# Products of constants in TensorE's idle gaps of the routing chain

## The chip, the cores and the metric

One core of a Trainium2 chip runs the whole program once. The metric is the device time of that execution in microseconds (us), as the median of several runs. TensorE (PE in the rows) multiplies matrices, its weight loads are shown as PEld; VectorE is DVE, ScalarE is ACT, GpSimd is POOL, and SyncE (SP) issues most of the transfers.

## What is computed

The reference is two transformer stacks one behind the other on 512 tokens of 1024 features. The change lies in the second stack, whose two layers end in a mixture of 32 experts. For each layer, cut to what matters:

```
xt = layer_norm(x + mixer(x))                       # 512 x 1024
g_prob = softmax(xt @ w_rg + b_rg)                  # 4 groups
grp = argmax(g_prob);  g_w = g_prob[grp]
e_logits = (xt @ w_re + b_re)[group grp]            # 8 experts in the group
top_v, top_i = top_k(e_logits, 2)
gate = softmax(top_v) * g_w
y[token] = sum over its 2 experts of gate * ((silu(x @ w1[e]) * (x @ w3[e])) @ w2[e])
```

The kernel gives each expert the list of its tokens, gathers their rows, multiplies them with the expert's weights and adds the results into the tokens' rows.

## The kernel before

The program is a list of stages. Each stage has one method per engine, and every engine runs its own methods in the order of the stages; signals (semaphores, `wait_ge` and `then_inc` in the code) hold them together. Nothing reorders the work of an engine: what stands first in the code of the method `pe` is done first by TensorE.

The change is in the stage `OutRoute`, which exists once per layer. It multiplies the mixer's output with the output weights, normalises the four blocks of 128 tokens, and then routes:

- **Logits.** `pe_blocks` ends with the turning of token block 3 (`pe_turn`, L3048) and its logits (`pe_logits`, 8 products with 36 columns in plain float32, L190). That is the last work of TensorE ahead of the method's own lines.
- **Choice.** VectorE (`route`) picks the group and the two experts of each token and writes `ohs`, the choices as zeros and ones (L3212). TensorE waits for it.
- **Ranks and counts.** `pe` multiplies `ohs` by a triangle of ones (L3061, L3064: the rank of a token in its expert's list, bank 0) and by ones (L3067: the counts, bank 2).
- **Lists.** VectorE (`lists`) turns ranks into two selection tiles (L3227, L3228 and two at L3230), and GpSimd (`pool`) builds what is to be sorted: tokens and gates, the last of it at L3253. TensorE waits for both and multiplies them, 8 products with 96 columns (L3073, bank 1).
- **Gather.** VectorE makes integers of the lists (L3238, L3239), and GpSimd gathers the rows of experts 0 and 1 by them (L3261).

The stage `Overflow` follows. Each engine reads the size of the longest list (L3518) and jumps over a loop that is only run for lists longer than 128.

The stage `Experts` begins on TensorE with the turning of the gathered rows (`pe_turn`, 8 products, L3343) and then takes the experts in order: 48 products of 128x512 in fp32r for the two first matrices of an expert, 24 for the third (all L190). ScalarE and VectorE split each piece of weights in a high and a low half beside that (L3408, L3463), four pieces ahead at most. The weights of an expert are three loads of 2 MB into six slots; SyncE issues a load when the slot is free (L352), and the loads from expert 1 on wait for the first gather.

The tiles that the change uses: `K.bank[3]` is a bank of PSUM that held the turned block 3 of the tokens (ScalarE has copied it out before that block's logits can start) and that `Experts.pe_turn` writes next; `K.ident` is the 128x128 identity and `K.hm` an array of masks, both float32 constants in SBUF.

Of the kernel before, what the change touches and what calls it, by code (L numbers as in the profile page):

```python
# [171 lines left out]
def bc(ap, axis, n):  # L172
    a = ap.unsqueeze(axis)
    sh = list(a.shape)
    sh[axis] = n
    return a.broadcast_to(sh)
# [248 lines left out]
class Stage:  # L425
# [9 lines left out]
    def pe(self, pe):  # L435
        pass
# [27 lines left out]
class Setup(Stage):  # L464
# [11 lines left out]
    def pe(self, pe):  # L476
        pe.wait_ge("d_x", "x")
# [33 lines left out]
class Turn(Stage):  # L511
# [17 lines left out]
    def pe_unit(self, pe, u):  # L529
        t, half = divmod(u, 2)  # L530
        src = self.src(t)
        if self.ready:
            pe.wait_ge(*self.ready(t))
        if u >= 4:
            pe.wait_ge("nx_lo", self.name, u - 4)
        for k in range(4):
            c = 128 * (4 * half + k)
            r = pe.e.transpose(self.ps(u)[:, k, :], src[:, c:c + 128], self.K.ident)  # L538
        r.then_inc(*self.S["nx_turn"](self.name, u))
# [2386 lines left out]
class OutRoute(Out):  # L2926
# [129 lines left out]
    def pe(self, pe):  # L3056
        K, S, l = self.K, self.S, self.l
        super().pe(pe)
        pe.wait_ge("rt_v", l, "ohs")
        bank, ohs = K.bank[0], self.ohs  # L3060
        pe.e.matmul(bank[:, 0:128], self.ustr, ohs, start=True, stop=False, skip_group_check=True)  # L3061
        for t in range(3):
            o = bank[:, 32 * t + 32:128].rearrange("p (t n) -> p t n", n=32)
            r = pe.e.matmul(o, self.ones, bc(ohs[:, 32 * t:32 * t + 32], 1, 3 - t), start=False, stop=t == 2,  # L3064
                            skip_group_check=True)
        r.then_inc(*S["rt_p"](l, "rank"))
        pe.e.matmul(K.bank[2][:, 0:128], self.ones, ohs, start=True, stop=True,  # L3067
                    skip_group_check=True).then_inc(*S["rt_p"](l, "counts"))
        pe.wait_ge("rt_g", l, "values")
        for k in range(2):  # L3070
            pe.wait_ge("rt_v", l, "os", k)
            for t in range(4):
                r = pe.e.matmul(K.bank[1][:, 0:96], self.OS[:, k, t, :], self.OV[:, k, t, :], start=k == 0 and t == 0,  # L3073
                                stop=k == 1 and t == 3)
        r.then_inc(*S["rt_p"](l, "lists"))

# [738 lines left out]
```

## Time and profile before

| | us |
|---|---|
| median of three runs | 3544.28 (3543.85 to 3545.45) |
| the profiled execution's own time | 3524.18 |
| its span, first to last instruction | 3522.9 |
| first routing chain, last logits to first expert product | 1929.19 to 1950.70 |
| second routing chain, the same | 2873.20 to 2894.19 |
| the experts of the first layer, from there to the last scatter | some 600 |
| the experts of the second layer | some 600 |

The profile is of one execution, which took 20.1 us less than the median of the runs. TensorE is busy for 93% of the span, at a mean granted clock of 0.960 of its full 2.4 GHz. In the rows, times are from the start of the span. A row of the view in order of time has the start, the length, the engine, the line, the tile written and the tiles read, shapes, the count, and in brackets how long the engine stood idle before it and for what. "mem" stands for plain float32 operands, "r" for fp32r; a plain float32 product leaves two records where an fp32r product leaves one.

### The profile page before, as it was taken

What the parts mean: (1) busy time and instruction counts of PE and PEld (TensorE: products, weight loads), DVE (VectorE), ACT (ScalarE), POOL (GpSimd) and SP (SyncE); (2) the same over time, 40 slices, a digit from 0 to 9 for tenths busy, and PEclk for the clock granted to TensorE, in tenths of its full rate; (3) what the DMA queues carried; (4) which work ended last, traced back from release to release, by engine and by line L of the source; (5) the groups of instructions that cost most, each with busy time, mean ns of one, the idle gap of its engine ahead of it and who ended that gap; (6) DMA issues with size and microseconds to landing.
All of it is one profiled execution on the core that took longest, in us unless ns stands there. A gap on an engine that the chain in (4) does not pass through costs nothing.

```text
span 3522.9 us, 42167 instructions
## 1 busy us (share of the span) xinstructions
PE 3264.1 (93%) x16658; PEld 2713.3 (77%) x16659; DVE 2231.0 (63%) x3430; ACT 1797.1 (51%) x2683; POOL 372.3 (11%) x327
## 2 busy tenths in 40 slices
PE   8889899999989999999998899999879889999995
PEld 6789777877778877878767778888667868888784
DVE  5755443435854443333576888899753769988896
ACT  4333342333332342333463688888632638888784
POOL 1101000000100000000041111111100101111110
PEclk9988999999989999999999999999989989999998
DMA  4210122221120122222203799988713248899984
GB/s 140 73 57 1 49 95 94 91 80 62 61 80 1 49 72 96 96 76 81 96 1 111 310 367 360 360 354 352 302 68 120 74 175 333 356 358 362 365 356 181
DMA packets 135162, 590.91 MB, mean 168 GB/s; under 512 B 29744, under 2 KB 35632, under 8 KB 110256
## 3 DMA queue, kind: packets, MB, share of 16 engines
q1 hardware_dynamic: 115664, 569.85, 41.9%
q0 software_dynamic: 19296, 18.30, 2.2%
q8 instruction: 135, 2.21, 0.2%
q14 instruction: 67, 0.55, 0.0%
HBM read 594.34 MB, written 44.04 MB: 181 GB/s over the span
## 4 chain that ended last, share of the span: by engine, by line
PE 35%; DMA 6%; DVE 5%; ACT 3%; issue 1%; SPq 0%; POOL 0%; DVEq 0%; ACTq 0%; POOLq 0%
PE ps L190 31%; DMA mem<-in_w_up 5%; PE ps L3343 1%; ACT r L3408 1%; DVE r L3463 1%; PE ps L3384 1%; PE ps L2446 0%; DMA mem<-in_w_gate 0%; DVE mem L2562 0%; ACT mem L3433 0%; DVE r L2874 0%; DVE r L2696 0%; ACT mem L2505 0%; DVE mem L2891 0%; ACT r L2841 0%
## 5 line engine op out<-in xcount | busy, mean ns | idle before, releaser
L190 PE MATMUL ps<-r,r 128*128 128x512 f32 (+4 forms) x11048 | 2594.1, 393 | 64.4 <-DVE r L2076 23.1
L190 PEld LDWEIGHTS ps<-r,r 128*128 128x128 f32 x11048 | 2045.5, 190 | 533.4 <-issue 61.4
L3463 DVE TENSOR_TENSOR r<-mem,r 128x1024 fp32r<-128x1024 f32 x768 | 902.4, 1220 | 129.2 <-ACT r L3408 122.6
L3408 ACT ACTIVATE r<-mem 128x1024 fp32r<-128x1024 f32 x768 | 788.4, 1061 | 218.3 <-PE ps L190 144.2
L693 ACT ACTIVATE r<-mem 128x512 fp32r<-128x512 f32 (+3 forms) x518 | 340.3, 664 | 906.6 <-PE ps L190 900.2
L728 DVE TENSOR_TENSOR r<-mem,r 128x512 fp32r<-128x512 f32 (+1 forms) x256 | 174.8, 688 | 421.5 <-ACT r L693 420.1
L730 DVE SCALAR_TENSOR_TENSOR r<-mem,r 128x512 fp32r<-128x512 f32 (+3 forms) x262 | 183.4, 716 | 279.5 <-ACT r L693 277.9
L3321 POOL DMA_INDIRECT xa<-mem,memu x64 | 102.5, 1602 | 958.6 <-ACT mem L3433 943.7
L3261 POOL DMA_INDIRECT mem<-xd,memu x64 | 98.6, 1541 | 60.1 <-PE ps L3343 35.8
L1667 PE MATMUL ps<-mem 128*128 128x65 f32 x800 | 99.8, 282 | 0.0
L1667 PEld LDWEIGHTS ps<-mem 128*128 128x128 f32 x800 | 96.7, 199 | 0.0
L1875 DVE RECIPROCAL mem<-ps 128x4 f32<-128x4 f32 x40 | 7.3, 182 | 132.8 <-PE ps L1667 132.6
L1793 ACT ACTIVATE mem<-ps 128x512 f32<-128x512 f32 (+1 forms) x96 | 46.6, 525 | 87.3 <-PE ps L1655 87.0
L3433 ACT ACTIVATE mem<-ps,mem 128x512 f32<-128x512 f32 x128 | 80.7, 686 | 12.6 <-PE ps L190 12.6
L3469 DVE TENSOR_TENSOR r<-ps,r 128x512 fp32r<-128x512 f32 x128 | 82.1, 681 | 3.9 <-ACT r L3413 3.9
L538 PE MATMUL ps<-mem 128*128 128x128 f32 x288 | 43.7, 301 | 43.8 <-DVE mem L3696 19.9
L3343 PEld LDWEIGHTS ps<-mem 128*128 128x128 f32 x512 | 68.1, 192 | 17.2 <-issue 12.1
L3343 PE MATMUL ps<-mem 128*128 128x128 f32 x512 | 69.0, 279 | 11.8 <-DMA mem<-xd,memu 11.8
L538 PEld LDWEIGHTS ps<-mem 128*128 128x128 f32 x288 | 35.6, 154 | 52.2 <-issue 28.4
L3413 ACT ACTIVATE r<-ps 128x512 fp32r<-128x512 f32 x128 | 68.6, 586 | 11.2 <-PE ps L3343 11.2
L1862 DVE TENSOR_REDUCE mem<-ps 128x1 f32<-128x512 f32 (+3 forms) x160 | 67.4, 480 | 6.7 <-PE ps L1625 6.4
L1652 PE MATMUL ps<-r,r 128*128 128x512 f32 (+3 forms) x160 | 65.6, 410 | 4.2 <-ACT r L1780 4.1
(393 smaller groups left out, 2819.1 us busy)
## 6 DMA issues: line engine op xcount, KB each, us to landing
mem<-in_w_up SPq DMA_DIRECT2D x80, 2048.0 KB, 18.2
mem<-in_w_down SPq DMA_DIRECT2D x80, 2048.0 KB, 7.9
mem<-in_w_gate SPq DMA_DIRECT2D x64, 2048.0 KB, 13.2
mem<-in_w_in SPq DMA_DIRECT2D x10, 2048.0 KB, 7.9
mem<-in_odd_w_qkv SPq DMA_DIRECT2D x6, 2048.0 KB, 8.5
mem<-in_w_o SPq DMA_DIRECT2D x4, 2048.0 KB, 10.6
mem<-in_rel SPq DMA_DIRECT2D x16, 512.0 KB, 3.3
mem<-in_even_w_in SPq DMA_DIRECT2D x3, 2048.0 KB, 8.0
```

The source lines that it names most:

```text
L190: r = e.matmul(out, a, b, start=start and i == 0, stop=stop and i == n - 1, skip_group_check=skip)
L693: act.e.activation(wh, w, ACT.Copy, scale=scale).then_inc(*self.S["dn_hi"](self.p0 + i))
L728: r = dve.e.tensor_tensor(wl, w, wh.bitcast(F32), SUB)
L730: r = dve.e.scalar_tensor_tensor(wl, w, job.gain[:, kk:kk + 1], wh.bitcast(F32), MUL, SUB)
L1667: r = pe.e.matmul(self.result(n)[:, 65 * t:65 * t + 65], src[:, c:c + 128], self.F.V[:, j, slot, :], start=j == 0, stop=j == t)
L3261: pool.e.indirect_dma_start(self.XG[e % 2], None, self.K.xd[:, :], bass.IndirectOffsetOnAxis(self.IDX[:, 1, e:e + 1], 0), bounds_check=S - ...
L3321: pool.e.indirect_dma_start(self.K.xa[:, :], bass.IndirectOffsetOnAxis(self.R.IDX[:, 1, e:e + 1], 0), self.YY[e % 2], None, bounds_check=S ...
L3343: r = pe.e.transpose(self.turned(half)[:, k, :], self.XG[e % 2][:, 4 * half + k::8], self.K.ident)
L3408: act.e.activation(wh, w, ACT.Copy).then_inc(*self.S["ex_wh"](self.l, e, i))
L3433: act.e.activation(self.YY[e % 2][:, 512 * n:512 * n + 512], self.K.bank[6 + n][:, :], ACT.Copy, scale=self.R.GT[:, e:e + 1]).then_inc(*se ...
L3463: dve.e.tensor_tensor(wl, w, wh.bitcast(F32), SUB).then_inc(*self.S["ex_wl"](self.l, e, i))
L3469: dve.e.tensor_tensor(self.XL[e % 2][:, k, :], self.turned(half), self.XH[e % 2][:, k, :].bitcast(F32), SUB).then_inc(*self.S["ex_xl"](sel ...
```

## The change

In `OutRoute.pe`, three calls of a new function are added: four products behind the logits (ahead of the wait for `ohs`), two behind the counts (ahead of the wait for what GpSimd builds), five behind the lists. Each product multiplies the identity by 512 columns of the masks into bank 3, in plain float32. It waits for nothing, signals nothing, and nothing reads it. Both layers have it: 22 products in all.

```diff
@@ class OutRoute @@
     def pe(self, pe):
         K, S, l = self.K, self.S, self.l
         super().pe(pe)
+        self.pe_busy(pe, 4)
         pe.wait_ge("rt_v", l, "ohs")
...
         pe.e.matmul(K.bank[2][:, 0:128], self.ones, ohs, start=True, stop=True,
                     skip_group_check=True).then_inc(*S["rt_p"](l, "counts"))
+        self.pe_busy(pe, 2)
         pe.wait_ge("rt_g", l, "values")
...
         r.then_inc(*S["rt_p"](l, "lists"))
+        self.pe_busy(pe, 5)
+
+    def pe_busy(self, pe, n):
+
+        for _ in range(n):
+            pe.e.matmul(self.K.bank[3][:, :], self.K.ident, self.K.hm[:, 0:4, :], start=True, stop=True)
```

On TensorE, from the logits to the lists of the first layer, the rows stood like this (`mem 128x36` are the logits, the 128x96 row with x8 the lists):

```order
L3048 MATMUL ps<-mem 128x128 x8
L190 MATMUL ps<-mem 128x36 x8
L3061 MATMUL ps<-r_128_146,r_128_149 128x128
L3064 MATMUL ps<-r_128_146,r_128_150 128x96
L3064 MATMUL ps<-r_128_146,r_128_150 128x64
L3064 MATMUL ps<-r_128_146,r_128_150 128x32
L3067 MATMUL ps<-r_128_146,r_128_150 128x128
L3073 MATMUL ps<-r_768_148,r_1024_147 128x96 x8
```

Now the same place reads (L3083 is the added product; the lines behind it are those of before, six to eight further down):

```order
L190 MATMUL ps<-mem 128x36 x8
L3083 MATMUL ps<-mem 128x512 x4
L3062 MATMUL ps<-r_128_146,r_128_149 128x128
L3065 MATMUL ps<-r_128_146,r_128_150 128x96
L3065 MATMUL ps<-r_128_146,r_128_150 128x64
L3065 MATMUL ps<-r_128_146,r_128_150 128x32
L3068 MATMUL ps<-r_128_146,r_128_150 128x128
L3083 MATMUL ps<-mem 128x512 x2
L3075 MATMUL ps<-r_768_148,r_1024_147 128x96 x8
```

Four products now stand between the logits and the ranks, and two between the counts and the lists; ranks and lists come after them on their engine.

On TensorE behind the lists, ahead of the jump over `Overflow`, before:

```order
L3073 MATMUL ps<-r_768_148,r_1024_147 128x96 x8
L3518 TENSOR_LOAD memu
L145 COMPARE_AND_BRANCH
...
L145 UNCONDITIONAL_BRANCH
L3343 MATMUL ps<-mem 128x128 x8
L190 MATMUL ps<-r_1024_156,r_1024_151 128x512
```

And now:

```order
L3075 MATMUL ps<-r_768_148,r_1024_147 128x96 x8
L3083 MATMUL ps<-mem 128x512 x5
L3526 TENSOR_LOAD memu
L145 COMPARE_AND_BRANCH
...
L145 UNCONDITIONAL_BRANCH
L3351 MATMUL ps<-mem 128x128 x8
L190 MATMUL ps<-r_1024_156,r_1024_151 128x512
```

Five products stand ahead of the jump and of the turning of expert 0's rows. On the other engines nothing is added or moved.

## Rows read from the trace of the kernel before

**Rows 1.** The page's head.

```profile
span 3522.9 us, 42167 instructions
```

**Rows 2.** Chain of waits in the first routing chain: start us, us, what.

```profile
1939.92 1.96 PE ps L3073 x8
...
1943.18 4.71 DMA mem<-xd,memu
...
1948.02 1.10 PE ps L3343 x4
```

**Rows 3.** Stretches: busy us of PE, PEld, DVE, ACT, POOL; granted clock, DMA share, GB/s.

```profile
1925.00:1931.00 6.00, 5.20 (x44) 4.84 (x43) 5.51 (x13) 2.57 (x4) 0.00 (x0) 1.00 0.45 178
1931.00:1954.80 23.80, 9.51 (x33) 7.78 (x33) 15.85 (x53) 6.57 (x9) 6.82 (x7) 0.50 0.42 153
1954.90:1963.00 8.10, 8.10 (x37) 6.52 (x36) 4.75 (x4) 6.02 (x6) 0.00 (x0) 1.00 1.01 425
...
2876.50:2900.30 23.80, 11.33 (x35) 9.34 (x36) 15.68 (x47) 7.16 (x10) 7.70 (x7) 0.50 0.45 170
```

**Rows 4.** In order of time, all engines, the first routing chain.

```profile
1929.19 2.00 PE L190 MATMUL ps<-mem 128*128 128x36 f32 x16 [0.80 <-ACT mem L3085]
...
1935.67 0.29 DVE L3212 TENSOR_TENSOR r<-mem 128x128 fp32r<-128x128 f32 x1
...
1936.01 0.48 PE L3061 MATMUL ps<-r,r 128*128 128x128 f32 x1 [4.82 <-DVE r L3212]
...
1936.29 0.76 PE L3064 MATMUL ps<-r,r 128*128 128x96 f32 x3
...
1936.88 0.45 PE L3067 MATMUL ps<-r,r 128*128 128x128 f32 x1
...
1937.49 0.41 DVE L3227 TENSOR_TENSOR mem<-mem,ps 128x256 f32<-128x256 f32 x1
...
1938.39 2.02 DVE L3230 TENSOR_TENSOR r<-mem 128x512 fp32r<-128x512 f32 x2
...
1939.92 1.94 PE L3073 MATMUL ps<-r,r 128*128 128x96 f32 x8 [2.58 <-POOL r L3253]
...
1948.02 1.94 PE L3343 MATMUL ps<-mem 128*128 128x128 f32 x8 [6.15 <-DMA mem<-xd,memu]
...
1950.70 13.34 PE L190 MATMUL ps<-r,r 128*128 128x512 f32 x48 [0.74 <-DVE r L3469]
```

**Rows 5.** In order of time, TensorE, the second routing chain.

```profile
2873.20 1.98 PE L190 MATMUL ps<-mem 128*128 128x36 f32 x16 [0.80 <-ACT mem L3085]
...
2883.93 1.95 PE L3073 MATMUL ps<-r,r 128*128 128x96 f32 x8 [2.58 <-POOL r L3253]
2891.51 1.94 PE L3343 MATMUL ps<-mem 128*128 128x128 f32 x8 [5.63 <-DMA mem<-xd,memu]
2894.19 14.22 PE L190 MATMUL ps<-r,r 128*128 128x512 f32 x48 [0.74 <-DVE r L3469]
```

**Rows 6.** In order of time, TensorE: wide plain float32 products at full clock.

```profile
317.61 1.99 PE L1701 MATMUL ps<-mem 128*128 128x256 f32 x8 [0.15 <-DVE mem L1862]
319.25 0.58 PE L1652 MATMUL ps<-r,r 128*128 128x512 f32 x1
```

**Rows 7.** Chain of waits, a later expert: start us, us, what.

```profile
1984.83 0.47 PE ps L3384 x4
1985.31 11.14 PE ps L190 x48
```

**Rows 8.** Waits in the first layer's experts: total us, times, longest; last SyncE's queue.

```profile
ACT r L3408 <- DMA mem<-in_w_up: 14.3, 11, 1.9
ACT r L3408 <- DMA mem<-in_w_gate: 14.1, 7, 2.9
...
SPq L352 <- PE ps L190: 540.8, 33, 20.5
```

**Rows 9.** Line L3518 on TensorE's queue: count, durations, first and last start.

```profile
L3518 PEldq TENSOR_LOAD <-memu x2: 308/396/484, 1941.1 to 2885.2; - x2
```

## The prediction

> **What bounds the kernel now.** I read the page's head first: the span is 3522.9 us [rows 1] and TensorE is at work nearly all of it, so a change that only adds work to TensorE can gain only where TensorE waits or runs slowly. The chain of waits then shows that in the routing chain the end is set by a file of short steps: the lists' products, 1.96 us, the gather of expert 0's rows, 4.71 us, the first half of their turning, 1.10 us [rows 2], then expert 0's products. The view of stretches shows the clock there: 1.00 up to 1931.0, 0.50 from there to 1954.8, 1.00 again; and in the second chain 0.50 from 2876.5 to 2900.3 [rows 3]. So 23.8 us of each chain run at the lower of the two levels, 1.2 GHz in place of 2.4. TensorE is in use for only 9.51 and 11.33 us of them [rows 3]. Only the steps that the chain of waits passes through can give time back: lists, turning, and the first of expert 0's products.
>
> The order of time shows the three gaps that are filled. Logits end at 1929.19 + 2.00 = 1931.19 and the ranks start at 1936.01: 4.82 us. Counts end at 1936.88 + 0.45 = 1937.33 and the lists start at 1939.92: 2.59 us. Lists end at 1941.86 and the turning starts at 1948.02: 6.15 us [rows 4]; in the second chain 5.63 us [rows 5].
>
> **What a product costs.** None of this shape is in the trace. The nearest rows are the wide plain float32 products: eight records of 256 columns, which are four products, start at 317.61, and the next line starts at 319.25 [rows 6]: 1.64 / 4 = 0.41 us each at full clock. Twice the columns make 0.82 us, and 1.64 us at half clock. So the fillings cost 3.3, 1.6 and 4.1 us at full clock, 6.6, 3.3 and 8.2 at half. At full clock all three fit in their gaps, with 1.5, 1.0 and 2.0 us (second chain 1.5) to spare; at half clock none does. What hides them is the wait for VectorE, GpSimd and the gather; what they cost without that cover is the third rival.
>
> **First gap.** In the second chain the clock fell 1.2 us after the logits (they end at 2873.20 + 1.98 = 2875.18 [rows 5], the clock falls about 2876.4), so the four products start at full clock and end about 2878.5. In the first it fell at 1931.0 [rows 3], while the logits still ran. There the products start at half clock. How soon dense products bring it back I take from expert 0: they start at 1950.70 and the clock is up at about 1954.9, 4.2 us; in the second chain 2894.19 and 2900.4, 6.2 us [rows 3 to 5]. With 4.2 us, 2.6 products are done at 1935.4, and the other 1.4 end at 1936.6, 0.6 late for the ranks. The ranks then run at full clock, and VectorE takes them only at 1937.49, while they were done at 1936.29 + 0.76 = 1937.05 [rows 4]: 0.44 us of slack, and half of their 1.04 us saved. So I put this gap at nothing. With 6.2 us the products end about 1937.6 and ranks at 1938.1, which takes 0.6 us of the next gain.
>
> **Lists.** At half clock the eight products take 1.94 us, 0.24 each [rows 4]. At full clock a narrow product takes about 2.00 / 16 = 0.125, from the logits. But the second four need the second of VectorE's two selection tiles, ready at 1938.39 + 2.02 = 1940.41 [rows 4]. So the end moves from 1941.86 to about 1940.41 + 0.5 + 0.1 = 1941.05: 0.8 us, not the full half of 1.94. The gather and the loads of weights behind it start that much earlier. Two chains: 1.6 us. The jump over the loop costs nothing more: TensorE's queue reads the length at 1941.1 [rows 9], with the lists' products still running, so it doesn't stand behind products that are under way.
>
> **Turning.** Four such products take 1.10 us in the chain at half clock [rows 2], 0.47 at full [rows 7]: 0.6 us a chain if the clock holds, 1.2 in both.
>
> **Expert 0.** Its 48 products take 13.34 and 14.22 us [rows 4, 5], those of a later expert 11.14 [rows 7]: 2.2 and 3.1, together 5.3 us, if the clock is up from their start and stays up.
>
> **Does it hold?** The five products end about 1941.05 + 4.1 = 1945.15. The rows land 0.8 earlier, about 1947.2, and expert 0 starts about 1949.6. Between lie some 4.4 us with nothing but eight narrow products. That the clock fell 1.2 us after such narrow work in one chain and before its end in the other [rows 3 to 5] speaks against its surviving every time; if it falls, the way back takes 4.2 to 6.2 us again, at half speed, and much of this term is lost. I take half of the terms that hang on it: 0.5 x (1.2 + 5.3) = 3.3 us.
>
> The Trainium skill says of transposes ("TensorE: Matmul & The Clock Gate", Part 4: PE-mode transpose) that they don't count as work for the clock as products do. Here the clock did fall around work of that kind, narrow products and turning, so the trace leans the same way; it is the ground of rival two.
>
> **Sum.** 1.6 + 3.3 = 4.9 us. The profiled execution's 3524.18 us would become 3519.3. That execution lies 20.1 us under the median of the runs; nothing in its rows says where the other executions lose those, so I carry the gain over unchanged: 3544.28 - 4.9 = 3539.4 us, 0.14% less. A measurement of this kernel tells about 0.2% (7.1 us) from no change, so this is inside it. In its own case the time lies between 3537.5 and 3542.
>
> **Rivals.**
> One: the clock stays up through every gap. Then all terms count: 1.6 + 1.2 + 5.3 = 8.1 us, 3536.2 us. For it: each gap left is under 2 us before the turning, and the clock fell only after low work. Against it: the 4.4 us ahead of expert 0. 17%.
> Two: the clock is up for the lists but down again before expert 0 in both chains, and the way back is as long as before: 1.6 us, 3542.7 us. 17%.
> Three, slower: plain float32 products of an identity don't lift the clock. Then the four take 6.6 us, to 1937.75, ranks end at 1938.8 and counts at 1939.1, the two behind them run to 1942.4, and the lists end at 1944.3, 2.4 us late. The five take 8.2 us, to 1952.5, where the rows would be there at 1948.02 + 2.4 = 1950.4: 2.1 us more, in the second chain 2.6. Together 4.5 + 5.0 = 9.5 us: 3553.8 us. It decides from the point at which the four products end later than 1936.5, past the slack of 0.44 us. Against it: in the first chain 1.64 us a product leaves no pause at all, and unbroken work brought the clock back both times at expert 0. 6%.
> Four: the experts are paced by their weights, not by TensorE. For it: ScalarE waited 11 times for one matrix and 7 times for another, 28 us together, and the runs are longer than the profile. Against it: the loads' own queue waited 540.8 us for TensorE to free a slot [rows 8], so an earlier expert 0 frees slots earlier. If it holds, only the earlier first gather counts, 1.6 us: 3542.7 us. 15%.
>
> **How the numbers follow.** The forecast has 42%, the rivals 17, 17, 6 and 15%, and 3% is left for waits for weights that fall otherwise, by some us to either side. Faster by over 0.2% is a time under 3537.2: rival one, 17%. Slower by over 0.2% is one over 3551.4: rival three, 6%. The rest, 77%, is within. The range goes from rival one less the runs' own spread, 3535.5, past rivals two and four to 3546, which holds a chain that loses a us or two; it leaves out rival three.
>
> **What would show it.** In the changed kernel's trace: added products of 0.82 us start to start where the clock is 1.00; the clock 1.00 from at latest 1936 to the lists, in both chains; lists ending 0.8 us earlier against the choice tile (L3212), the gather starting as much earlier; expert 0's 48 products between 11.1 and 13 us. Added products still running when `ohs` is ready, or behind a landed gather, would show rival three; a clock of 0.50 when expert 0 starts, with over 13 us for its 48, rival two; a faster expert 0 with ScalarE waiting longer for weights soon after, rival four. I would be wrong altogether if the time moved by more than 10 us, which nothing here can do.

## The result, and the profile after

| | median, us | lowest to highest | runs |
|---|---|---|---|
| before | 3543.61 | 3535.66 to 3545.66 | 20 |
| after | 3532.64 | 3516.95 to 3544.29 | 20 |

The ratio is 0.9971, 95% interval 0.996 to 0.9982: faster by 10.3 us, between 6.4 and 14.2. The forecast was 3539.4 us, 4.9 us faster, with a range from 3535.5 to 3546. The time fell out of it at the low end.

The page of the kernel after, its head:

```profile
span 3531.8 us, 42255 instructions
```

The span went up from 3522.9 us [rows 1], while the median went down. So the two spans can't be compared with each other. In the order of time the last logits of the first chain start at 1941.22 us; they started at 1929.19 [rows 4]. These 12.0 us were lost ahead of the chain, in code that the change doesn't touch. What the change did has to be read within each chain.

After, TensorE in order of time, first chain and then second: start us, us, engine, line, tiles, shapes, count, and in brackets the idle time ahead and what ended it. The rows at L190 with 36 columns are the logits, L3083 is the added product, L3075 the lists, L3351 the turning; a product of 512 columns makes two records.

```profile
1941.22 1.97 PE L190 MATMUL ps<-mem 128*128 128x36 f32 x16 [0.80 <-ACT mem L3093]
1943.03 5.38 PE L3083 MATMUL ps<-mem 128*128 128x512 f32 x8
...
1948.74 1.93 PE L3083 MATMUL ps<-mem 128*128 128x512 f32 x4
1951.95 1.20 PE L3075 MATMUL ps<-r,r 128*128 128x96 f32 x8 [1.27 <-POOL r L3261]
1952.98 6.22 PE L3083 MATMUL ps<-mem 128*128 128x512 f32 x10
1959.62 1.13 PE L3351 MATMUL ps<-mem 128*128 128x128 f32 x8 [0.42 <-DMA mem<-xd,memu]
1961.90 11.42 PE L190 MATMUL ps<-r,r 128*128 128x512 f32 x48 [1.15 <-DVE r L3477]
...
2885.33 3.53 PE L190 MATMUL ps<-mem 128*128 128x36 f32 x16 [0.80 <-ACT mem L3093]
...
2897.26 1.20 PE L3075 MATMUL ps<-r,r 128*128 128x96 f32 x8 [0.84 <-POOL r L3261]
2898.30 4.52 PE L3083 MATMUL ps<-mem 128*128 128x512 f32 x10
2903.22 1.13 PE L3351 MATMUL ps<-mem 128*128 128x128 f32 x8 [0.41 <-DMA mem<-xd,memu]
2905.50 11.41 PE L190 MATMUL ps<-r,r 128*128 128x512 f32 x48 [1.15 <-DVE r L3477]
```

Lists take 1.20 us where they took 1.94, the turning 1.13 for 1.94, expert 0's 48 products 11.42 and 11.41 for 13.34 and 14.22 [rows 4, 5]. The gap ahead of the turning, 6.15 and 5.63 us, is down to 0.42 and 0.41.

After, stretches of time: busy us of PE, PEld, DVE, ACT, POOL; granted clock, DMA share, GB/s:

```profile
1943.70:1947.00 3.30, 3.30 (x6) 1.36 (x5) 2.98 (x22) 0.22 (x1) 0.00 (x0) 0.53 0.80 318
1947.00:1953.80 6.80, 5.53 (x23) 3.10 (x22) 6.10 (x21) 0.20 (x1) 2.79 (x4) 0.99 0.00 1
1953.80:1957.00 3.20, 3.20 (x5) 1.29 (x4) 2.17 (x3) 3.15 (x4) 2.24 (x2) 0.50 0.17 33
1957.00:1961.90 4.90, 3.33 (x14) 1.61 (x13) 3.32 (x5) 1.83 (x3) 0.42 (x2) 0.99 0.56 156
1961.90:1973.40 11.50, 11.50 (x51) 9.39 (x52) 5.44 (x5) 7.07 (x7) 0.64 (x1) 1.00 0.99 416
...
2892.30:2905.50 13.20, 10.80 (x41) 5.61 (x39) 11.58 (x27) 5.19 (x7) 5.25 (x7) 1.00 0.17 40
2905.50:2917.00 11.50, 11.50 (x51) 9.39 (x52) 5.45 (x5) 7.08 (x7) 0.63 (x1) 1.00 1.00 421
```

In place of 23.8 us at 0.50 [rows 3], the first chain has two dips: one right behind the logits, one right behind the lists. Each time the clock comes back while the added products run. In the second chain it fell ahead of the logits, which take 3.53 us where they took 1.98 [rows 5], and is back at 1.00 by 2892.30. In both chains expert 0 starts at 1.00.

After, the chain of waits in the first chain (start us, us, what):

```profile
1951.95 1.21 PE ps L3075 x8
...
1954.46 5.03 DMA mem<-xd,memu
...
1959.62 0.70 PE ps L3351 x4
```

Against [rows 2] the lists give 0.75 us, the turning 0.40; the gather, 5.03 us for 4.71, takes 0.32 back.

### The profile page after: what moved, and what is told of

Same layout as the page of the kernel before. It is cut to its first block, busy times and chain, and to the rows that moved or that the text cites. A ratio compares the mean times of both kernels' runs of the same rounds, so it can differ in the third digit from the quotient of the medians.

```text
span 3531.8 us, 42255 instructions
## 1 busy us (share of the span) xinstructions
PE 3297.4 (93%) x16702; PEld 2734.1 (77%) x16703; DVE 2232.0 (63%) x3430; ACT 1796.0 (51%) x2683; POOL 369.4 (10%) x327
## 4 chain that ended last, share of the span: by engine, by line
PE 36%; DMA 6%; DVE 5%; ACT 3%; issue 1%; SPq 0%; POOL 0%; DVEq 0%; ACTq 0%; POOLq 0%
PE ps L190 32%; DMA mem<-in_w_up 4%; PE ps L3351 1%; DMA mem<-in_w_gate 1%; DVE r L3471 1%; PE ps L3392 1%; ACT r L3416 1%; PE ps L2446 0%; DVE mem L2562 0%; DVE r L2874 0%; ACT mem L2505 0%; DVE r L2696 0%; ACT mem L3441 0%; DVE mem L2891 0%; ACT r L2841 0%
## 5 line engine op out<-in xcount | busy, mean ns | idle before, releaser
L190 PE MATMUL ps<-r,r 128*128 128x512 f32 (+4 forms) x11048 | 2594.7, 394 | 67.0 <-DVE r L2076 23.1
L190 PEld LDWEIGHTS ps<-r,r 128*128 128x128 f32 x11048 | 2047.8, 190 | 534.5 <-issue 64.0
L538 PE MATMUL ps<-mem 128*128 128x128 f32 x288 | 44.0, 304 | 43.2 <-DVE mem L3704 19.6
L538 PEld LDWEIGHTS ps<-mem 128*128 128x128 f32 x288 | 36.4, 156 | 51.3 <-issue 28.1
L3351 PEld LDWEIGHTS ps<-mem 128*128 128x128 f32 x512 | 66.9, 191 | 7.5 <-issue 2.4
L1622 PE MATMUL ps<-r,r 128*128 128x512 f32 (+3 forms) x160 | 63.0, 440 | 8.0 <-DVE r L1849 3.2
L1652 PE MATMUL ps<-r,r 128*128 128x512 f32 (+3 forms) x160 | 66.4, 415 | 4.2 <-ACT r L1780 4.1
```

What stands on the lines that cost most here:

```text
L190: r = e.matmul(out, a, b, start=start and i == 0, stop=stop and i == n - 1, skip_group_check=skip)
L3351: r = pe.e.transpose(self.turned(half)[:, k, :], self.XG[e % 2][:, 4 * half + k::8], self.K.ident)
```

## A measure that doesn't depend on the rest of the program

For each profile I take the time from the end of the `ohs` tile on VectorE (L3212 before, L3220 after) to the end of expert 0's 48th product. Before it is 1935.67 + 0.29 = 1935.96 to 1964.04, 28.1 us; after 1947.98 to 1973.32, 25.3 us. All profiles of this study, first chain / second chain, in us:

| kernel | idle ahead of turning | clock as expert 0 starts | 48 products | whole |
|---|---|---|---|---|
| before | 6.15 / 5.63 | lost / lost | 13.34 / 14.22 | 28.1 / 28.4 |
| after | 0.42 / 0.41 | held / held | 11.42 / 11.41 | 25.3 / 23.6 |
| e1, e11: after again | 0 to 0.56 | held, four times | 11.41 | 24.7 / 23.6, 25.5 / 23.9 |
| e2: the four alone | 6.35 / 5.67 | lost / lost | 13.66 / 14.21 | 27.8 / 28.4 |
| e3: the five alone | 0.27 / 0 | held / held | 11.43 / 11.43 | 25.8 / 26.2 |
| e4: transposes | 3.61 / 2.45 | lost / lost | 14.15 / 12.97 | 30.7 / 26.7 |
| e5: 4, 2 and 3 | 2.01 / 2.03 | lost / lost | 13.79 / 13.35 | 27.6 / 25.9 |
| e6: 4, 0 and 5 | 0 / 0 | held / held | 11.42 / 11.45 | 25.0 / 26.0 |
| e7: 8, 4 and 10 | 0 / 0 | held / held | 11.43 / 11.43 | 30.8 / 30.8 |
| e8: one more ahead | 0 / 0.28 | held / held | 11.41 / 11.42 | 24.8 / 23.5 |
| e9: before, other gaps | 6.67 / 6.06 | lost / lost | 13.16 / 13.97 | 28.4 / 28.6 |
| e10: after, other gaps | 1.76 / 0.24 | lost / held | 12.95 / 11.41 | 26.5 / 23.5 |
| e12: e10 with 7 in chain one | 0.24 / 0.34 | held / held | 11.42 / 11.42 | 25.2 / 23.6 |

The chains of before and e9, which are the same code, differ by 0.3 and 0.2 us, those of the changed kernel's three profiles by up to 0.8 and 0.3; so much is scatter. The change itself gains 2.8 + 4.8 = 7.6 us in its own profile, 8.3 in e1 and 7.2 in e11.

## The experiments

**The change again (e1, e11).** No edit; two more comparisons of the changed kernel.

> The changed kernel again, for more paired runs and a second trace. Theory A: all that the change does is to hold the clock; then each chain, from the end of the choice tile (VectorE's ohs) to the end of expert 0's first 48 products, is 2.7 to 4.8 us shorter than the 28.1 and 28.5 us of before, the clock is 1.00 when expert 0 starts in both chains, and the median is 7 to 9 us under the kernel before. Theory B: some 3 us more come from outside the two chains; then the chains show 7 to 8 us again but the median is 11 us or more under it.

> The changed kernel once more, on the same chip as the two with the other gaps, so that the three stand against the same runs of the kernel before. By its chains (25.33 and 23.62 us, 24.65 and 23.54 in its two profiles so far, against 28.05 and 28.42) 7.5 to 8.3 us, ratio 0.9977 to 0.998; half of the turning's and expert 0's terms, as forecast, would be 4.9 us, 0.9986. The interval of these rounds is about 0.003 wide and may hold both; the chains of its profile tell them apart.

Measured: ratio 0.9999 (0.9982 to 1.0015) and 0.9968 (0.9946 to 0.999). With the first, 0.9971, the mean of the three is 0.9979, 7.4 us of 3542, close to what the chains show. By the three intervals this mean is open by some 0.001, 3.5 us, so it can't tell 7.6 us from the forecast's 4.9; the chains do. No single comparison settles a gain of this size: one of the three shows none at all, though its chains are 8.3 us shorter.

**The parts alone (e2, e3).**

```diff
 e2:  self.pe_busy(pe, 4)
-     self.pe_busy(pe, 2)
-     self.pe_busy(pe, 5)
 e3:
-     self.pe_busy(pe, 4)
-     self.pe_busy(pe, 2)
      self.pe_busy(pe, 5)
```

> Only the four products behind the logits; the two behind the counts and the five behind the lists are left out. Theory A: the clock is up for ranks and lists (lists end about 0.7 us earlier against ohs), falls in the wait for the gather, and expert 0's 48 products take 13 to 14.5 us as before: 1 to 2 us gained in all. Theory C (once the clock has been up at the lists it also survives the wait for the gather): expert 0's 48 take about 11.4 and the gain is that of the whole change.

> Only the five products behind the lists. Theory A: lists at half clock as before (1.94 us), the five products start at half clock and take 5 to 7 us, so they end within 1 us of the gather's landing; the clock is up when expert 0 starts, its 48 take 11.4 to 12 us: gain 4 to 6 us in all. If the five end after the gather has landed, the turning waits for them and up to 1 us a chain is lost again. Theory C: half clock at expert 0 at least in one chain, gain under 2 us.

Measured: e2 1.0008 (0.9991 to 1.0025), e3 0.9991 (0.9975 to 1.0006); chains 56.2 and 52.0 us together, against 56.5 before. In e2, TensorE in order of time in the first chain:

```profile
1946.11 1.20 PE L3074 MATMUL ps<-r,r 128*128 128x96 f32 x8 [3.04 <-POOL r L3259]
1953.66 1.94 PE L3349 MATMUL ps<-mem 128*128 128x128 f32 x8 [6.35 <-DMA mem<-xd,memu]
1956.34 13.66 PE L190 MATMUL ps<-r,r 128*128 128x512 f32 x48 [0.74 <-DVE r L3475]
```

The four make these lists fast, and then all is as before; in the second chain the lists, too, ran at 0.50. In e3, the same view:

```profile
1948.49 1.94 PE L3073 MATMUL ps<-r,r 128*128 128x96 f32 x8 [2.58 <-POOL r L3259]
1950.23 6.08 PE L3081 MATMUL ps<-mem 128*128 128x512 f32 x10
...
1958.86 11.43 PE L190 MATMUL ps<-r,r 128*128 128x512 f32 x48 [1.15 <-DVE r L3475]
```

The lists are slow, the five start at half clock and take 6.08 us, and expert 0 still has the full clock. So the five alone carry 4.5 us of the gain, though the clock was at 0.50 when they began.

**Transposes in place of products (e4).** Seven 128x128 transposes for each product.

```diff
-        for _ in range(n):
-            pe.e.matmul(self.K.bank[3][:, :], self.K.ident, self.K.hm[:, 0:4, :], start=True, stop=True)
+        for k in range(7 * n):
+            c = 128 * (k % 4)
+            pe.e.transpose(self.K.bank[3][:, c:c + 128], self.K.hm[:, k % 4, :], self.K.ident)
```

> In place of each added product stand seven turnings (128x128 transposes of the same masks by the identity), which keep TensorE in use for about the same 0.85 us. By the Trainium skill (TensorE: Matmul & The Clock Gate, Part 4: PE-mode transpose) they don't count as work for the clock: clock 0.50 from about the logits to expert 0 as before, the turnings at half clock overrun the gaps, and the time is that of before or up to 5 us longer. If turnings count like products, the clock is up at expert 0 and the time is that of the changed kernel.

Measured: 1.0001 (0.998 to 1.0022). First chain, stretches and order of time:

```profile
1935.60:1938.40 2.80, 2.80 (x16) 2.80 (x15) 2.49 (x16) 0.22 (x1) 0.00 (x0) 0.50 0.74 300
1939.00:1940.20 1.20, 1.20 (x12) 1.01 (x10) 1.10 (x6) 0.00 (x0) 0.16 (x1) 1.00 0.00 0
...
1956.85:1960.00 3.15, 3.15 (x7) 2.48 (x8) 0.55 (x1) 0.18 (x1) 0.65 (x1) 0.50 1.01 416
```

```profile
1935.32 4.92 PE L3084 MATMUL ps<-mem 128*128 128x128 f32 x28
...
1945.28 5.69 PE L3084 MATMUL ps<-mem 128*128 128x128 f32 x35
1954.57 1.13 PE L3352 MATMUL ps<-mem 128*128 128x128 f32 x8 [3.61 <-issue]
```

The clock rose from 0.50 to 1.00 while nothing but transposes ran on TensorE, the 28 from 1935.32 to 1940.24. The Trainium skill ("TensorE: Matmul & The Clock Gate", Part 4: PE-mode transpose) says of transposes, with durations for bf16, that full rate doesn't engage for them. For these in plain float32 the rows show that it does, and the measurement decides. The clock was lost all the same when expert 0 came: 3.61 and 2.45 us of idle time stand ahead of the turning. In the second chain the transposes end that much ahead of the rows. In the first the rows landed at 1951.32 by the chain of waits, 0.35 us behind the last transpose, and the turning began only 3.26 us later. No wait that the profile shows explains this delay, and what held TensorE there is open; so e4 tells what transposes do to the clock, and not whether 35 of them would have been enough.

**How far the last filling must reach (e5, e7).** Three and ten products behind the lists in place of five; e7 doubles the other two as well.

```diff
 e5:
-        self.pe_busy(pe, 5)
+        self.pe_busy(pe, 3)
 e7:
-        self.pe_busy(pe, 4)
+        self.pe_busy(pe, 8)
-        self.pe_busy(pe, 2)
+        self.pe_busy(pe, 4)
-        self.pe_busy(pe, 5)
+        self.pe_busy(pe, 10)
```

> Three products behind the lists in place of five (4, 2, 3), so some 2 us of idle time return ahead of the turning. Theory A (what holds the clock is that the last products reach the landing of the gather): the clock is lost again before or during expert 0 in at least one chain, whose 48 products then take 12.5 to 14 us; from ohs to the end of the 48 the chains are 25.5 to 28 us, in place of 23.5 to 25.3. Theory D, that of the prediction's doubt (it is lost ahead of expert 0 about half the time with five as well): no difference between three and five beyond chance; 23.5 to 25.3 again in one chain or the other.

> Twice as many products in each gap (8, 4, 10): what they cost without cover. At 0.86 us each the eight end 1.9 us behind ohs or later, the four end about 6.4 us behind it, so the lists are 2.5 us late, and the ten end about 16.2 us behind ohs where the rows landed at 12.4: expert 0 about 6 us later than in the changed kernel, its 48 at 11.4 us. Chains 29.5 to 31.5 us, against 23.5 to 25.3 with the change and 28.1 and 28.4 before; 8 to 14 us slower than the changed kernel, 2 to 6 us slower than before. If the clock were worth more than the chains show (theory B), it would still be faster than before.

Measured: e5 1.0000 (0.9984 to 1.0017), e7 1.0008 (0.9992 to 1.0024). TensorE in order of time, first chain, e5 and then e7:

```profile
1950.52 4.50 PE L3083 MATMUL ps<-mem 128*128 128x512 f32 x6
1957.04 1.39 PE L3351 MATMUL ps<-mem 128*128 128x128 f32 x8 [2.01 <-DMA mem<-xd,memu]
1959.31 13.79 PE L190 MATMUL ps<-r,r 128*128 128x512 f32 x48 [0.89 <-DVE r L3477]
```

```profile
1955.04 8.81 PE L3083 MATMUL ps<-mem 128*128 128x512 f32 x20
1963.69 1.05 PE L3351 MATMUL ps<-mem 128*128 128x128 f32 x8
1965.88 11.43 PE L190 MATMUL ps<-r,r 128*128 128x512 f32 x48 [1.15 <-DVE r L3477]
```

With three the clock is back at 1.00 and is lost again behind the 2.01 us that they leave free: 48 products cost 13.79 us, and of the 7.6 us of both chains 3.0 are left. Doubled, the fillings hold the clock, but the steps wait for them and no longer for VectorE or the rows: no idle time is left ahead of lists and turning, and the chains are 2.7 and 2.4 us longer than before.

**The other two fillings (e6, e8).** e6 leaves out the two behind the counts; e8 adds one product ahead of the last logits.

```diff
 e6:
-        self.pe_busy(pe, 2)
 e8:
         self.pe_turn(pe, 3)
+        pe.e.matmul(self.K.bank[0][:, :], self.K.ident, self.K.hm[:, 0:4, :], start=True, stop=True)
         self.pe_logits(pe, 3)
```

> Without the two products behind the counts (4, 0, 5). Theory A: only the lists can be lost, 0.7 us a chain where the clock falls ahead of them (with the four alone it fell 3.5 us behind ohs in one chain, 5.5 in the other), and the five then start at half clock; expert 0's 48 still 11.4 us. Chains 24 to 26.3 us. If the two were needed for expert 0 as well, its 48 take over 12.5 us in a chain.

> The change, and one more product (into bank 0, free there) between the turning of token block 3 and its logits, where TensorE waits 0.80 us for ScalarE. Theory A: the logits keep the full clock where they ran at half (in one traced chain they took 3.53 us in place of 1.97), worth up to 1.6 us in some chains and nothing in others; it costs at most 0.1 us, as 0.86 us stand in a gap of 0.80. Chains 23.5 to 25.3 us from ohs as with the change; median within 3 us of it.

Measured: e6 0.9986 (0.9966 to 1.0007), e8 0.9973 (0.9951 to 0.9994). In e6's second chain, TensorE in order of time:

```profile
2895.67 1.95 PE L3074 MATMUL ps<-r,r 128*128 128x96 f32 x8 [3.14 <-POOL r L3260]
2897.41 6.56 PE L3082 MATMUL ps<-mem 128*128 128x512 f32 x10
...
2906.21 11.45 PE L190 MATMUL ps<-r,r 128*128 128x512 f32 x48 [1.15 <-DVE r L3476]
```

Without the two, the clock was lost ahead of these lists: the lists at half clock and five products that then end late cost 2.4 us in this chain, and nothing in the first, whose lists were fast. With one more ahead of the logits, the dip behind the logits is gone from both chains; from `ohs` on they are no shorter than e1's. The dip isn't always free, though. In e11's second chain, where it began in the logits, the ranks came 1 us and the lists 0.3 us late. And logits at half clock make `ohs` itself late, which the measure leaves out: in the kernel after's second chain they took 3.53 us, and `ohs` ended 7.97 us behind their start. In both chains of e8 they take 1.98 us and `ohs` ends 6.76 us behind their start, as in before. Why the clock fell ahead of those logits is open.

**The same in other gaps (e9, e10).** Six products ahead of the first down product of each half of both feed-forward layers, four behind the last expert's turning of its hidden rows; e9 on the kernel before, e10 on the changed one.

```diff
         if job.mode == "tok":
+            if job.first and kk == 0 and job.group in (4, 10):
+                for _ in range(6):
+                    pe.e.matmul(self.acc(job, 0)[:, :], self.K.ident, self.K.hm[:, 0:4, :], start=True, stop=True)
             pe.wait_ge("ff_lo", self.name, 16 * job.half + 15)
...
                 self.pe_turn_hidden(pe, e)
+            if e == NE - 1:
+                for _ in range(4):
+                    pe.e.matmul(self.K.bank[5][:, :], self.K.ident, self.K.hm[:, 0:4, :], start=True, stop=True)
```

> The kernel before, with its routing chains untouched, and the same product of constants put into six other gaps: six ahead of the first down product of each half of both feed-forward layers (TensorE idle 5.79 us there, four places, and then at 0.50 clock for about 3 to 5.5 us), four behind the turning of the last expert's hidden rows (idle 4.14 us ahead of its 24 down products, two places). Theory (dense products of constants up to the end of a gap hold the clock, whatever the gap): clock 1.00 at the first product behind each gap; the 16 or so products behind each feed-forward gap, 5.6 to 6.6 us at half clock, take about 3.8, so 1.5 to 2.7 us a place, 6 to 11 us in four; the 24 products of the last expert take 5.7 in place of 8.05, 2.3 us, 4.7 in two; together 10 to 15 us, a ratio of about 0.9965 to 0.9975. Rival (the chip takes back elsewhere what is held here, so that the program's mean clock and time are as before): the gaps look as the theory has them, but the time is within 0.05% of the kernel before and dips of the clock stand at places that had none. Rival (what stands behind a gap is paced by VectorE's splitting, not by TensorE): the products behind the gap come at 1.00 but wait in between, and under 4 us are gained.

> The changed kernel with the same six further gaps filled. Theory: the two gains add, since the places lie apart: 7.5 us of the routing chains and 10 to 15 us of the other gaps, 17 to 23 us below the kernel before, ratio about 0.9935 to 0.995; mean granted clock about 0.97. Rival (taken back elsewhere): no faster than the changed kernel alone or the gaps alone. Rival (paced by the splitting): 7.5 to 12 us, 0.9965 to 0.998.

Measured: e9 0.996 (0.9945 to 0.9974), e10 0.9927 (0.9902 to 0.9951), 25.9 us. The first feed-forward gap and the last expert, TensorE in order of time, before and then e9:

```profile
549.54 30.67 PE L190 MATMUL ps<-r,r 128*128 128x512 f32 x119 [5.78 <-DVE r L2076]
...
2537.05 8.05 PE L190 MATMUL ps<-r,r 128*128 128x512 f32 x24 [4.14 <-DVE r L3463]
```

```profile
541.96 5.31 PE L2083 MATMUL ps<-mem 128*128 128x512 f32 x12
547.82 32.46 PE L190 MATMUL ps<-r,r 128*128 128x512 f32 x138 [0.54 <-DVE r L2076]
...
2535.70 5.83 PE L190 MATMUL ps<-r,r 128*128 128x512 f32 x24 [0.70 <-DVE r L3469]
```

A product behind the gap costs 32.46 / 138 = 0.235 us in e9; 119 of them would be 28.0, where before took 30.67: 2.7 us. The other three gaps give 1.4, 2.4 and 1.3 in the same way, the last experts 2.2 and 1.6 (8.05 and 7.36 us down to 5.83 and 5.81): 11.6 us, inside the interval of 9.2 to 19.5. With e10 both gains stand together: its chains give 6.6 us, and with the 11.6 that makes some 18, at the low end of the interval of 17.4 to 34.7. So the chip doesn't take back elsewhere what is held here, and the splitting doesn't pace these products.

But e10 also shows the one chain with five last products that lost the clock, its first; TensorE in order of time, and the stretch behind:

```profile
1941.92 4.52 PE L3086 MATMUL ps<-mem 128*128 128x512 f32 x10
1948.20 1.13 PE L3354 MATMUL ps<-mem 128*128 128x128 f32 x8 [1.76 <-DMA mem<-xd,memu]
1950.48 12.95 PE L190 MATMUL ps<-r,r 128*128 128x512 f32 x48 [1.15 <-DVE r L3483]
```

```profile
1951.00:1953.00 2.00, 2.00 (x6) 1.54 (x5) 0.02 (x1) 0.00 (x0) 0.12 (x1) 0.50 1.03 434
```

Here the clock had been 1.00 at the lists, so the five took 4.52 us and not 6.22, and the rows landed 1.76 us after them. In the kernel after, the clock was lost at the lists of the first chain, which slowed the five and by that let them reach to the rows. That is how its first chain held, and it was luck. The two cases also part the gap from the filling: in the second chains of the changed kernel the same five products take the same 4.52 us, the rows land 0.34 to 0.43 us behind them in place of 1.76, and the clock is held.

**More where the rows come later (e12).** e10 with e8's product, three behind the counts, and in the first chain seven behind the lists.

```diff
-        self.pe_busy(pe, 2)
+        self.pe_busy(pe, 3)
-        self.pe_busy(pe, 5)
+        self.pe_busy(pe, 5 if l else 7)
```

> The changed kernel with the six further gaps filled, one more product ahead of the last logits, three (not two) behind the counts, and in the first chain seven (not five) behind the lists. What it tells apart: in eighteen chains with last products so far (two, three or five of them, and turnings) the clock was held to expert 0 wherever TensorE sat idle 0.6 us or less between the filling and the turning, and lost wherever it sat 1.76 us or more; in the first chain, if the clock is not lost at the lists, five products end at +9.5 us (counted from the end of the ohs tile) and the rows land at +11.3, so there the gap is 1.8 us and the clock is lost. Theory (the gap ahead of the turning decides): with seven, ending at +11.2 to +11.4, the first chain holds the clock even so, expert 0's 48 products take 11.4 us and end at +25.0 to +25.4; the second as in the changed kernel, +23.4 to +23.7. If the clock is lost at the lists in the first chain, seven end at about +12.9 and the chain at +26.5 to +27, 1.3 us worse than with five. Rival (chance, or what lies ahead of the chain, decides): a clock lost ahead of expert 0 though the gap is under 0.6 us. Time: 17 to 23 us below the kernel before, ratio 0.9935 to 0.995, as for the six gaps with the change as it was; the interval does not tell the two apart.

(The chains with something behind the lists were twenty, not eighteen: with three, five or ten products, or with transposes.) Measured: 3513.4 against 3535.88 us, ratio 0.9932 (0.9914 to 0.9949). First chain in order of time, and the whole of both chains by stretches:

```profile
1932.37 6.24 PE L3087 MATMUL ps<-mem 128*128 128x512 f32 x14
1938.84 1.13 PE L3355 MATMUL ps<-mem 128*128 128x128 f32 x8 [0.24 <-DMA mem<-xd,memu]
1941.12 11.42 PE L190 MATMUL ps<-r,r 128*128 128x512 f32 x48 [1.15 <-DVE r L3484]
```

```profile
1922.40:1952.50 30.10, 26.87 (x101) 16.82 (x101) 20.65 (x56) 12.47 (x15) 6.08 (x7) 1.00 0.58 224
2865.00:2893.50 28.50, 25.17 (x97) 16.07 (x97) 20.60 (x56) 12.47 (x15) 5.87 (x7) 1.00 0.57 224
```

The clock is 1.00 throughout, and the seven end 0.24 us ahead of the rows. Over all profiles the clock was held in the 17 chains with at most 0.56 us of idle time ahead of the turning, and lost in the 11 with 1.76 us or more; none lay between. With e5 on one side and e12 on the other of e10, this gap is what tells held from lost at this place of the program; no other place was tried in this way, and in the first chain e10 and e12 are one profile each. e10 is faster than e11 beside it, 3516.62 against 3527.14 us; e12 had no run of the changed kernel beside it, and against e10 itself it is too close to tell.

## Why the prediction missed

**The sum as it came out.** Terms in us, both chains together:

| term | forecast | after |
|---|---|---|
| lists end earlier | 1.6 | 0.73 + 0.76 = 1.5 |
| gather, lists' end to turning | 0 | -0.31 + 0.87 = 0.6 |
| turning to expert 0's start | half of 1.2 | 0.4 + 0.4 = 0.8 |
| expert 0's 48 products | half of 5.3 | 1.92 + 2.81 = 4.7 |
| together | 4.9 | 7.6 |

**Price and fit of a product.** Forecast 0.82 us; ten records in 4.52 us are five of 0.90, and the four records behind the counts in 1.93 are two of 0.97, the pipeline's end counted in. In e7, ten take 8.81, 0.88 each. Right to a tenth. At full clock the first two fillings fit their gaps about as forecast: e1's second chain has 1.33 and 1.37 us left there, for 1.5 and 1.0. The third left far less than the forecast 2.0 and 1.5, as told below.

**First gap at nothing, lists 0.8 a chain.** Both right to 0.1 us in this profile; in e11's second chain the first gap cost 0.3 us of the lists' gain. e2 shows the second by itself, in its first chain, where the lists end 0.75 us earlier and nothing behind them is faster.

**Turning and expert 0 at full clock.** Mis-sized a little. The first half of the turning took 0.70 us in the chain, not 0.47, which was a row of another turning (L3384), and expert 0 keeps 11.4 us by the order of time; 11.14 was a row of the chain of waits, set against 13.34 and 14.22 from the order of time, which made this term 0.6 us too large.

**"Does it hold?": the step that failed.** It set the five products' end 2.0 us ahead of the rows, counted 4.4 us with little work, took that for an even chance that the clock is lost, and halved 6.5 us to 3.3. Measured are 5.5. That a stretch without work can lose the clock here was right: with 1.76 to 2.03 us free ahead of the turning, in e10's first chain and in e5, it was lost. But in the changed kernel the five left at most 0.56 us. Where the clock is lost at the lists, they run partly at half clock and end later, up to the rows; where it isn't, in the second chain, the rows land sooner, 0.87 us in the profile. The step took the price at full clock in the one case and the old landing in the other. All six chains of the changed kernel held the clock to expert 0, which the prediction had at even odds.

**The rivals.** One had the sum, 8.1 us, where the chains show 7.2 to 8.3, but not the way to it. Its clock stays up through every gap; in all three first chains of the changed kernel it fell behind the lists and came back while the five ran, and in e10, where it did stay up there, it was lost ahead of expert 0. That the first chain reached this rival's sum was luck. Two is real where the filling is too short (e5, e10's first chain), and didn't occur in the kernel after. Three fell: plain products lift the clock, and the chains got shorter; a filling that ends too late costs as it said, but for the reason that e7 shows, too many. Four fell. From the turning behind expert 0's products to the turning of the last expert's hidden rows, the six chains of the changed kernel take 570.9 us on average and the four of before and e9 570.6, single ones 568.4 to 572.0: what the chains gain isn't lost again among the experts. And in the first layer's experts ScalarE waits about as long for weights as before, 14.3 + 14.1 us [rows 8]. After, waits in the same layer: total us, times, longest:

```profile
ACT r L3416 <- DMA mem<-in_w_gate: 18.5, 9, 3.5
ACT r L3416 <- DMA mem<-in_w_up: 10.6, 7, 2.1
```

**The range.** Its low end lies only 0.7 us under rival one's 3536.2. That was called the runs' own spread, but the three runs of before spread by 1.6 us, 20 of them by 10, and 20 of after by 27. Rival one's gain off this comparison's own median of before is 3543.61 - 8.1 = 3535.5; the median lies 2.9 us below that, and no row of the chains has those. Of the 6.8 us by which the forecast is off, 2.7 are the step above and 0.7 the lower median of before; the other 3.4 stand in no row. The same goes for "more than 10 us, which nothing here can do": the interval reaches from 6.4 to 14.2, and only its lower part is shown in the chains. Whether the rest is anything but the executions' scatter is open.

## What to carry to other kernels

Where dense TensorE work follows an idle wait, look at the granted clock behind the wait; if it is 0.50 there, repeating a product of constants until just ahead of the wait's end bought 1.3 to 4.8 us a place here, with nothing else changed. Count the filling for each place by itself, at the price of the clock that it will run at, from its start to just ahead of the landing. Two products too few lost 4.6 of 7.6 us (e5), five at full clock that ended 1.76 us early lost the clock (e10), and doubled fillings cost 2.5 us a chain more than none (e7). Judge such an edit by a stretch of the trace that starts and ends with it, in several profiles, since one comparison of three showed no gain.

## What the runs showed of the chip that I had not expected

- Executions of one kernel differ with the mean clock that they were granted. Of the kernel before's 23 runs beside e9, the shortest took 3526.25 us at 0.959, the longest 3552.81 at 0.952: 26.6 us for 0.007. Three runs that agree within 1.6 us tell nothing of this.
- Code that a change doesn't touch took 12.0 us longer in one profile than in the other, more than the whole gain.
- 128x128 transposes lifted the clock from 0.50 to 1.00 (e4).
- A clock that is lost early can keep a later one: the half speed of the five products in the first chain is what made them long enough.
